# Six of eight z blocks as three rounded products, and sixteen modulation dots moved into the convolution

## What was changed

z blocks 2 to 7 become three products, as xBC has them: ScalarE writes the rounded weights (`zhi`, two buffers) and once the rounded input (`zin_hi`); GpSimd writes the rests, those of the weights in place over the ring's buffer. ScalarE rounds block j + 2 right behind taking block j out of its bank. The last two products' weights of the mixer's output now wait for the end of z blocks 6 and 7, since the new buffers lie where they are loaded to.

Sixteen modulation dots move into the convolution: instead of 8 dots at q = 1 to 7 there are now 24, one at each q from 1 to 22 and two at q = 23. The 8 dots behind the scan are gone, and one dot instead of two follows each z block. So the ring's order in the z stage becomes z0, a, z1, z2, a, z3, z4, a, z5, z6, a, z7, and two modulation blocks no longer go to `xres` and `lnb` but through the ring.

```diff
@@ -49,14 +49,15 @@
 FRONT_PARTS = 3
 ADA_TILES = PARTS * KD
 FRONT_ROWS = 3
-Z_DOTS = (2,) * 8
+Z_DOTS = (1,) * 8
 CONV_TILES = (16, 17, 18, 19, 0, 1, 2, 3, 4, 5, 6, 7, 20, 21, 8, 9, 10, 11, 12, 13, 14, 15, 22, 23)
 CONV_WITH_CTX = tuple(q for q, ct in enumerate(CONV_TILES) if ct < CTX_CT)
 OUT_BLOCKS = INNER // P // 2
-CONV_DOTS = tuple((1, m, q) for m, q in enumerate((1, 1, 2, 3, 4, 5, 6, 7)))
-HELD_GATE_ROWS = (FRONT_ROWS, FRONT_ROWS + 1)
+CONV_BLOCKS = tuple((0, FRONT_ROWS + b) for b in range(KD)) + tuple((1, b) for b in range(KD // 2))
+CONV_DOTS = tuple((l, ADA_FIRST[l] + 2 * b + j, min(2 * n + j + 1, 23)) for n, (l, b) in enumerate(CONV_BLOCKS) for j in range(2))
+CONV_LOADS = 9
 DEFERRED = 2
-SCAN_DOTS = KD - 4
+Z_SPLIT = 2
 BIG = 1.0e30
 MASKED = 2.0 ** 100
 TINY = 2.0 ** -120
@@ -192,6 +193,9 @@
     cst = sb(ctx, "constants", [P, 7, P])
     vec = sb(ctx, "channel_vectors", [P, V_COLS])
     xres = sb(ctx, "x_residual", [P, TT, D])
+    with ExitStack() as s:
+        zlo = [sb(s, f"z_weights_lo{j}", [P, 2048], F32R) for j in range(RING)]
+        zin_hi = sb(s, "z_input_hi", [P, KD, T], F32R)
     wring = [sb(ctx, f"weight_block{s}", [P, 2048]) for s in range(RING)]
     lnb = sb(ctx, "ln_gain_bias", [P, 2, D])
     gate = [sb(ctx, f"gate{j}", [P, D]) for j in range(2)]
@@ -243,6 +247,10 @@
             sb(x, "first_x_tokens", [P, 2, INNER])
             dtw_split = sb(x, "dt_weights_split", [P, KD, P], F32R)
         with ExitStack() as x:
+            sb(x, "first_x_tokens_and_output", [P, 14336])
+            zin_lo = sb(x, "z_input_lo", [P, KD, T], F32R)
+            zhi = [sb(x, f"z_weights_hi{j}", [P, 2048], F32R) for j in range(2)]
+        with ExitStack() as x:
             sb(x, "first_x_tokens_", [P, 2, INNER])
             out_w = [sb(x, f"out_weights{j}", [P, 2, D]) for j in range(2)]
             uT = sb(x, "output_input_T", [P, TT, INNER // P, P])
@@ -353,8 +361,6 @@
         hyf, hyt = (lnt[:, j, :].rearrange("p (c t) -> p c t", c=2) for j in range(2))
 
     held_rows = (gate[1][:, :], gap[:, 0:D])
-
-    held_gate_rows = [lnb, xres]
 
     def hyena_u(ct):
 
@@ -540,14 +546,12 @@
           lambda n: by_bank(("ada0", n // 2)) if n in (1, 3, 4) else by_count())
     for n in range(XBC_CT // 2):
         stage("xbc", n, [columns("m_in_blocks", INNER // BLK + CONV_TILES[2 * n] // 2)], lambda n: lo_made(2 * n + 1))
-        if 1 <= n < 5:
-            stage_ada(1, n - 1, n)
-    stage_ada(0, FRONT_ROWS + 2, FRONT_ROWS + 4)
-    ada_dots[0] += 4
-    staged = FRONT_ROWS + 4
+        for l, b in CONV_BLOCKS[n - 1:n] if 1 <= n < XBC_CT // 2 - 1 else CONV_BLOCKS[n - 1:] if n else ():
+            stage_ada(l, b, b + 1)
+    staged = FRONT_ROWS + KD
     for b in range(8):
         stage("z", b, [columns("m_in_blocks", b)], lambda n: by_bank(("z", n)))
-        upto = FRONT_ROWS + 4 + sum(Z_DOTS[:b + 1]) // 2
+        upto = FRONT_ROWS + KD + (sum(Z_DOTS[:b + 1]) + 1) // 2
         stage_ada(0, staged, upto)
         staged = upto
     stage_ada(0, staged, staged + 4)
@@ -633,6 +637,11 @@
         slot, loaded = ring.slot(n)
         eng.wait_ge(ring.loaded[slot], loaded)
         return ring.buffers[slot]
+
+    def z_slot(j):
+
+        ring, n = place["z", j]
+        return ring.slot(n)[0]
 
     def conv_tile(q):
 
@@ -703,7 +712,7 @@
         sp.dma_start(cst[:, 1:7, :], A["constants"][:, P:7 * P].rearrange("p (a b) -> p a b", a=6)).then_inc(sem("constants_in"), 16)
         sp.dma_start(aneg[:], A["m_a_log"].rearrange("o a b -> (o a b)").partition_broadcast(P)).then_inc(sem("scan_rows_in"), 16)
         sp.dma_start(dskip[:], A["m_d"].rearrange("o b -> (o b)").partition_broadcast(P)).then_inc(sem("scan_rows_in"), 16)
-        weights(7, at("ada0_rows", FRONT_ROWS + 2))
+        weights(7, at("xbc", CONV_LOADS))
         sp.wait_ge(sem("mixer_input_lo"), KD)
         for dst, src in [
             (fv[:, 0:1], A["h_f_b1"].rearrange("o f -> f o")), (fv[:, 1:2], A["h_f_b2"][0, 0:1, :].rearrange("o f -> f o")),
@@ -713,17 +722,9 @@
             sp.dma_start(dst, src).then_inc(sem("filter_network_in"), 16)
         sp.dma_start(one_or_pair, A["scan_constants"][:, 0:P]).then_inc(sem("scan_constants_in"), 16)
         sp.dma_start(sums_rest[2 * HEADS:P, :], A["scan_constants"][2 * HEADS:P, P:]).then_inc(sem("scan_constants_in"), 16)
-        sp.dma_start(xres[:], rows("ada_rows0", HELD_GATE_ROWS[1])).then_inc(sem("held_gate_rows1_in"), 16)
-        weights(at("ada0_rows", FRONT_ROWS + 2), at("z", 0))
-        sp.wait_ge(sem("x_weighted_first_used"), 2)
-        sp.dma_start(lnb[:], rows("ada_rows0", HELD_GATE_ROWS[0])).then_inc(sem("held_gate_rows0_in"), 16)
-        weights(at("z", 0), at("z", 1))
+        weights(at("xbc", CONV_LOADS), at("z", 1))
         wait_full(sp, ("S2", 1, GROUPS - 1))
-        for b in (4, 5):
-            sp.dma_start(out_w[b], rows("m_out_blocks", b)).then_inc(sem(f"out_weights{b}_in"), 16)
-        wait_full(sp, ("yoff", 1, GROUPS - 1, 1))
-        for b in (6, 7):
-            sp.dma_start(out_w[b], rows("m_out_blocks", b)).then_inc(sem(f"out_weights{b}_in"), 16)
+        sp.dma_start(out_w[4], rows("m_out_blocks", 4)).then_inc(sem("out_weights4_in"), 16)
         weights(at("z", 1), at("z", 2) + 1)
         sp.wait_ge(sem("scan_mixed"), 1)
         for b in range(OUT_BLOCKS):
@@ -731,6 +732,9 @@
                 sp.dma_start(out_w[b], rows("m_out_blocks", b)).then_inc(sem(f"out_weights{b}_in"), 16)
             if b + 3 < 8:
                 weights(at("z", b + 2) + 1, at("z", b + 3) + 1)
+        for b, j in ((6, 6), (5, 7), (7, 7)):
+            wait_full(sp, ("z", j))
+            sp.dma_start(out_w[b], rows("m_out_blocks", b)).then_inc(sem(f"out_weights{b}_in"), 16)
         sp.dma_start(xres[:], A["x"].rearrange("o (t p) d -> p (o t) d", p=P)).then_inc(sem("x_in"), 16)
         sp.wait_ge(sem("sine"), 3)
         sp.dma_start(hdram, hid[:, 0, :]).then_inc(sem("hidden_stored"), 16)
@@ -966,8 +970,30 @@
                     elif g == GROUPS - 1:
                         last.then_inc(sem("x_weighted_first_used"), 1)
 
+        def z_split_products(j, t):
+
+            tokens = slice(t * P, (t + 1) * P)
+            if t == 0:
+                pe.wait_ge(sem("z_weights_hi"), j - Z_SPLIT + 1)
+                if j == Z_SPLIT:
+                    pe.wait_ge(sem("z_input_lo"), 1)
+            b = begin(("z", j)) if t == 0 else plan(("z", j))[0]
+            for k in range(KD):
+                for n, x in enumerate((zin_hi, zin_lo)):
+                    mm(ps[b][:, t * BLK:(t + 1) * BLK], x[:, k, tokens], zhi[j % 2][:, k * BLK:(k + 1) * BLK], start=(k + n == 0), stop=False)
+            if t == 0:
+                pe.wait_ge(sem("z_weights_lo"), j - Z_SPLIT + 1)
+            lo = zlo[z_slot(j)]
+            for k in range(KD):
+                last = mm(ps[b][:, t * BLK:(t + 1) * BLK], zin_hi[:, k, tokens], lo[:, k * BLK:(k + 1) * BLK], start=False, stop=(k == KD - 1))
+            if t == TT - 1:
+                last.then_inc(full[b], 1)
+
         def z_products(j, t, k0, k1):
 
+            if j >= Z_SPLIT:
+                z_split_products(j, t)
+                return
             w = block_in(pe, place["z", j])
             b = begin(("z", j)) if t == 0 and k0 == 0 else plan(("z", j))[0]
             for k in range(k0, k1):
@@ -1465,6 +1491,13 @@
             pool.wait_ge(sem("weights_hi"), q + 1)
             wait_full(pool, ("xbc", q - 2))
             pool.tensor_tensor(wlo[q % 2][:, :, :], half_block("xbc", q), whi[q % 2][:, :, :].bitcast(F32), ALU.subtract).then_inc(sem("weights_lo"), 1)
+        pool.wait_ge(sem("z_input_hi"), 1)
+        wait_full(pool, ("S2", 1, GROUPS - 1))
+        pool.tensor_tensor(zin_lo[:, :, :], hT[:, :, T:2 * T], zin_hi[:, :, :].bitcast(F32), ALU.subtract).then_inc(sem("z_input_lo"), 1)
+        for j in range(Z_SPLIT, 8):
+            pool.wait_ge(sem("z_weights_hi"), j - Z_SPLIT + 1)
+            slot = z_slot(j)
+            pool.tensor_tensor(zlo[slot][:, :], wring[slot][:, :], zhi[j % 2][:, :].bitcast(F32), ALU.subtract).then_inc(sem("z_weights_lo"), 1)
         peer(0)
         phase_end(pool, 1)
         wait_full(pool, ("hout", 3))
@@ -1649,10 +1682,20 @@
                              scale=vec[:, V_NW + ct:V_NW + ct + 1])
                 last.then_inc(read[b], 1)
 
+        def z_weights_hi(j):
+            block = block_in(act, place["z", j])
+            if j == Z_SPLIT:
+                wait_full(act, ("yoff", 1, GROUPS - 1, 1))
+            f(zhi[j % 2][:, :], block[:, :], ACT.Copy).then_inc(sem("z_weights_hi"), 1)
+
+        act.wait_ge(sem("x_weighted_first_used"), 2)
+        f(zin_hi[:, :, :], hT[:, :, T:2 * T], ACT.Copy).then_inc(sem("z_input_hi"), 1)
         for j in range(8):
             if j >= 2:
                 act.wait_ge(sem("y_gated"), j - 1)
             copy_out(("z", j), zs[j % 2], None, ACT.Silu)
+            if Z_SPLIT <= j + 2 < 8:
+                z_weights_hi(j + 2)
             if j % 2:
 
```

(13 more changed lines are left out.)

## The program it belongs to

```python
proj = h @ w_in                       # h: 256 x 1024
z, proj = proj[..., :2048], proj[..., 2048:]
xbc = silu(conv_grid(proj[..., :3072]) + bias)   # xbc: x (2048), B (512), C (512)
dt = softplus(proj[..., 3072:] + dt_bias)
y = forward scan + backward scan + x * d_skip
u = y * silu(z)                       # then an RMS norm per group of 512
out = (u * rsqrt(mean(u * u) + eps) * norm_w) @ w_out
```

## Baseline

| | |
|---|---|
| Median of three runs | 1871.03 us |
| The profiled execution's own time | 1868.47 us |
| Span of its trace | 1866.7 us |
| TensorE matmul busy over the span | 1660.6 us (89%) |
| VectorE busy | 1447.9 us (78%) |
| ScalarE busy | 596.4 us (32%) |
| GpSimd busy | 540.4 us (29%) |
| xBC products | 36.0 to 178.1 us |
| z block 0, mixed into the scan's last step | 258.5 to 268.7 us |
| z blocks 1 to 7 | 268.9 to 323.3 us |
| output product | 324.2 to 354.2 us |
| VectorE in its 14 dots ahead of the layer norm, without a wait | 331.35 to 351.2 us |
| ScalarE rounding of one xBC weight tile (128x1024), `weights_hi` | 1.05 us |

### Its profile

One profiled execution on the slowest core, in us unless ns is written; L12 is line 12 of the kernel. 1 busy time (PEld: TensorE's weight loads), 2 busy tenths in 40 slices (PEclk: granted clock), 3 DMA queues, 4 the chain that ended last, 5 costly groups with the idle time before them and its releaser, 6 DMA issues.

```text
span 1866.7 us, 18265 instructions
## 1 busy us (share of the span) xinstructions
PE 1660.6 (89%) x5432; PEld 911.6 (49%) x5432; DVE 1447.9 (78%) x3491; ACT 596.4 (32%) x1483; POOL 540.4 (29%) x543
## 2 busy tenths in 40 slices
PE   8998999999989987989899998989999978778786
PEld 3787588545544433334333776545444423223332
DVE  6777895877678778988887799787787778777755
ACT  4564854232222223333323211122222323222221
POOL 0343000033333333333343000033333434333342
PEclk9999999999999999999999999989999999998999
DMA  8341249899999999999999676499999999999996
GB/s 354 142 142 46 113 157 366 333 349 426 418 424 426 427 426 424 387 426 422 409 421 425 270 293 237 196 416 426 426 427 409 425 427 418 426 427 413 426 426 286
DMA packets 96423, 664.34 MB, mean 356 GB/s; under 512 B 11421, under 2 KB 13438, under 8 KB 17476
## 3 DMA queue, kind: packets, MB, share of 16 engines
q0 software_dynamic: 74304, 536.90, 69.0%
q1 hardware_dynamic: 22020, 126.27, 17.5%
HBM read 662.02 MB, written 1.11 MB: 355 GB/s over the span
## 4 chain that ended last, share of the span: by engine, by line
PE 39%; DMA 24%; DVE 18%; issue 4%; ACT 1%; PEld 1%; PEldq 0%; DVEq 0%; POOL 0%; POOLq 0%; ACTq 0%
DMA expert_rows<-in_p_uv,chosen_experts 23%; PE bank L1193 22%; DVE dot_products L2580 6%; PE bank L1149 3%; PE bank L974 3%; PE bank L1051 3%; DVE silu_c_row_and_products L1928 1%; PE bank L1408 1%; ACT weight_diagonal L1751 1%; PE bank L989 1%; PE bank L1090 1%; PEld bank L1193 1%; PE bank L1230 1%; DMA expert_rows<-in_p_uv,half_row_indices 1%; PE bank L1311 1%
## 5 line engine op out<-in xcount | busy, mean ns | idle before, releaser
L1193 PE MATMUL bank<-expert_rows,weight_diagonal 128*128 128x512 f32 x2048 | 960.4, 613 | 163.7 <-ACT weight_diagonal L1751 160.5
L1458 POOL DMA_INDIRECT expert_rows<-in_p_uv,chosen_experts x508 | 479.3, 944 | 1176.7 <-PE bank L1193 770.5
L2580 DVE SCALAR_TENSOR_TENSOR dot_products<-expert_rows,bank 128x1024 f32<-128x1024 f32 x512 | 625.1, 1221 | 239.6 <-DMA expert_rows<-in_p_uv,chosen_experts 224.6
L1193 PEld LDWEIGHTS bank<-expert_rows,weight_diagonal 128*128 128x128 f32 x2048 | 381.6, 194 | 671.8 <-issue 394.7
L1751 ACT ACTIVATE weight_diagonal<-constants,expert_weights 128x128 f32<-128x128 f32 x512 | 178.2, 394 | 241.3 <-DVE expert_weights L2508 232.7
L1743 ACT ACTIVATE expert_gelu<-expert_dots 128x2 f32<-128x2 f32 x260 | 52.9, 203 | 612.8 <-DVE dot_products L2580 612.6
L1467 POOL TENSOR_TENSOR weights_lo<-weight_block,weights_hi 128x1024 fp32r<-128x1024 f32 x22 | 53.2, 2417 | 121.1 <-ACT weights_hi L1514 121.1
L934 PE MATMUL bank<-mixer_input_T_hi,weights_hi 128*128 128x512 f32 (+1 forms) x192 | 74.1, 386 | 3.8 <-DVE mixer_input_T_lo L2019 3.2
L2119 DVE SCALAR_TENSOR_TENSOR conv_work_or_state<-bank,channel_vectors,conv_work_or_state 128x252 f32<-128x252 f32 (+2 forms) x192 | 70.8, 423 | 4.1 <-ACT conv_work_or_state L1571 3.3
L934 PE MATMUL bank<-mixer_input_T_hi,weights_lo 128*128 128x512 f32 (+1 forms) x192 | 72.2, 376 | 0.0
L934 PE MATMUL bank<-mixer_input_T_lo,weights_hi 128*128 128x512 f32 (+1 forms) x192 | 72.0, 375 | 0.0
(11 more groups left out here) (340 smaller groups left out, 1923.3 us busy)
## 6 DMA issues: line engine op xcount, KB each, us to landing
weight_block<-in_ada_rows SPq DMA_DIRECT2D x22, 1024.0 KB, 6.8
weight_block<-in_m_in_blocks SPq DMA_DIRECT2D x20, 1024.0 KB, 6.4
hyena_weight_block<-in_ada_rows SPq DMA_DIRECT2D x15, 1024.0 KB, 7.2
hyena_weight_block<-in_h_in_blocks SPq DMA_DIRECT2D x12, 1024.0 KB, 6.9
weight_block<-in_wq_blocks SPq DMA_DIRECT2D x11, 1024.0 KB, 7.7
expert_rows<-in_p_uv,chosen_experts POOLq DMA_INDIRECT x508
out_weights<-in_m_out_blocks SPq DMA_DIRECT2D x6, 1024.0 KB, 7.7
weight_block<-in_ada_shift SPq DMA_DIRECT2D x4, 1024.0 KB, 12.2
```

Of the source, the lines that this page charges most:

```text
L1193: last = mm(ps[b][:, :], dg[n % DIAG][:, :], uv[slot][:, D + h * 512:D + (h + 1) * 512], start=(r == 0 and k == 0), stop=end)
L1458: pool.indirect_dma_start(uv[slot][:, :], None, A[f"p_uv{l}"], bass.IndirectOffsetOnAxis(ap=chosen[:, s_, k:k + 1], axis=0)).then_inc(uv_l ...
L2580: stt(prod[:, :], uv[slot][:, 0:D], 1.0, rows_t, ALU.mult, ALU.mult, accum_out=dots[:, s_, k + j:k + j + 1]).then_inc(sem("dots_done"), 1)
```

## On the chip

New time over old: 1.0161, so slower.

The changed kernel takes 1899.64 us (median of four runs, 1898.29 to 1901.9); the kernel before took 1871.47 us beside it. One of its four runs took 2144.2 us and is left out of the ratio, which is 1.0161, with a 95% interval of 1.0149 to 1.0174: slower by 28 us by the medians, 30 us by the ratio. That is the direction that was forecast, but 3.6 us above the upper end of the range (1896).

What follows compares the result with a forecast made beforehand. The prediction took TensorE to bound the changed stretch before, but not after, when late z loads would. Its sum was 1871 + 11 (z) + 1 (behind z) + 4 (convolution) = 1887 us; it predicted 1886 us, range 1874 to 1896.

Steps and rivals of the forecast that it cites:

- the prediction's own sum: Whole kernel: 1871 + 11 + 1 + 4 = 1887 us, while the time predicted was 1886 us.
- the z stage: z blocks: three rounds of waiting for late loads put the end of z 8 to 14 us later.
- the way behind z7: After z: first modulation block lands later, VectorE's 14 dots end with or just behind the output product; 0 to 3 us more.
- the convolution: Before the scan: VectorE busy 72.1 of 94 us, 16 more dots of 1.33 us make 93.4 us; 3 to 6 us more.
- loop of 19 to 21 us for two blocks: z blocks: dot, load, rounding, rest and 32 products in a row, where two plain blocks take about 15.5 us.
- The saving that the split products could bring: z blocks: six blocks of 5.8 us instead of 7.17 us save about 8 us, if TensorE stayed the limit.
- lower bound of 4.5: Loads of z3, z5 and z7: at least 4.5 us by estimate, 6.7 us in the median.
- three dots right ahead of the scan: End of the convolution: three of the 16 more dots, 1.33 us each, stand at the last two short tiles.
- The eight dots taken from behind the scan: Behind the scan: these dots lay beside TensorE's work, so removing them gives nothing.

## Looking back

### Why the prediction had the direction right and the size too small

The kernel became slower by 28.2 us (1871.47 to 1899.64 us), where 15 were forecast (1871 to 1886 us; the prediction's own sum gave 1887). The main cause is that the loads of z3, z5 and z7 became the slowest link of the z stage, which grew by 13.2 us. With one modulation dot behind each z block, the ring of four buffers hands the buffer for z3 over only after the dot behind z1, that for z5 after the dot behind z3, and that for z7 after the dot behind z5. Then a load of 4.7 to 4.8 us, ScalarE's rounding of 1.9 us and GpSimd's rest of 4.6 us stand in a row ahead of TensorE. When the eight dots and their four blocks were moved behind z7, so that no z load waited for VectorE, z7 ended 18.2 us earlier (326.6 us instead of 344.8), with the same split products.

This cause was forecast, and nearly in its size. What failed are the two other terms of the sum: the way behind z7 was put at 1 us (0 to 3) and measured 6.4, and the convolution was put at 4 us (3 to 6) and measured 8.2.

Point by point:

- **The z stage was forecast 8 to 14 us longer, by a loop of 19 to 21 us for two blocks. It holds.** The stage grew by 13.2 us, and the odd blocks ended 20.5 us apart. One part was not seen, the clock. Ahead of z3's last products TensorE waited 1.2 us for ScalarE, made 16 products in 2.2 us at a granted clock of 1.00, and waited 2.5 us for GpSimd; behind this wait its granted clock is 0.50, the level of 1.2 GHz. Eight products then take 2.08 us instead of 0.96, and the sixteen behind them 2.33 instead of 1.87: 1.6 us in each loop. That the load came in after 4.7 us, near the lower bound of 4.5 that the prediction estimated and not at the median of 6.7, made up for it; that the two cancelled is luck. The Trainium skill ("TensorE: Matmul & The Clock Gate", "HAM oscillation — how this bites in real kernels") describes this pattern, a wait for a load in every round of a loop, after which the products run at half clock; the trace agrees in the pattern, with 0.50 in the stretch behind the wait, though TensorE waits here for ScalarE and GpSimd.

- **The saving that the split products could bring was forecast as 8 us at most.** With the dots and their blocks behind z7, and so the z loads in time, z1 to z7 took 49.0 us (277.6 to 326.6), against 54.2 us with plain products before the change: 5.2 us. So the saving can be had, but not in the changed kernel.

- **The convolution was forecast at 3 to 6 us, by the sum of VectorE's time over the stage. This step failed, in its size and in its reason.** 8.2 us were lost. With the sixteen dots of the tiles q = 1 to 16 cut to 8 columns, the scan began no earlier (z1 at 277.55 us, 277.35 in the changed kernel); with the last five cut, z1 began at 271.43 us, 5.9 us earlier. In the kernel before, VectorE has pauses until 167.4 us, and from there it works without a pause into the scan. So a dot behind that point costs time, and it costs all of it: the five together took 5.3 us less when they were cut, and the scan's first large operation came 5.2 us earlier. The prediction counted three dots right ahead of the scan; there are five, and one of them took 1.77 us, because GpSimd was subtracting. The rest of the 8.2 us, 2.3 us, is not settled by a run. Part of it can be read. With the five dots cut, the scan's first large VectorE operation still came 1.8 us later than before the change: about 1.2 us is what the cut dots still took, and 0.6 us comes from the dot ahead of them, at 167.39 us, which took 2.38 us beside GpSimd. Besides, in 180 to 200 us the granted clock was 0.66, against 0.91 before; what this costs is not shown.

- **Behind z7, 0 to 3 us were forecast. This term was mis-sized: it is 6.4 us.** The mechanism was right: the output product's last weights wait for z7, SyncE issues in order, and x and the modulation blocks queue up behind them. But the late dots cost more than their own lateness. TensorE's output product ended 1.9 us later behind z7 than before, because it waited 1.66 us in its middle for modulation columns that these dots make. VectorE's dots ended 1.0 us behind the product. Then the two halves of the layer norm's input, of which one had been done beside TensorE before, stood one behind the other, 2.1 us. And after this wait of 3.3 us TensorE's granted clock was 0.50, and the way from its first transposes to the first query product took 3.7 us instead of 2.2. With x and two modulation blocks issued ahead of the wait for z7, the way from z7 to the first query product was 36.8 us again, as before the change, and the kernel took 1892.46 us.

- **The eight dots taken from behind the scan were forecast to give nothing. That agrees with the traces**: TensorE paces the stretch of z block 0 in both, and z0 and z1 both start 8.2 us later than before.

- **What no term held was GpSimd's hold on VectorE.** With two dots behind the even z blocks, the release of z3's buffer should have come early; the second dot started 1.2 us into GpSimd's subtraction and took 5.34 us instead of 1.22, so the load left at the same time as in the changed kernel (286.52 against 286.85 us), and the kernel only fell to 1894.83 us. In the changed kernel, too, the dots of the convolution took 1.46 us in the mean instead of 1.22, but all except the last few hid in VectorE's pauses; in the loop over z3, z5 and z7 the dots ran beside no subtraction, so the chain of waits passes no held operation there. The Trainium skill ("SBUF — State Buffer", "Who interferes with whom") states that a VectorE instruction with two SBUF inputs contends with a GpSimd instruction that reads SBUF, and that the one that comes second is blocked. The trace agrees: the dot ended 1.1 us after GpSimd (286.48 against 285.39 us), while the multiply-adds of the convolution, which read a bank and one tile in SBUF, kept their 0.39 to 0.49 us.

The three parts, 8.2, 13.2 and 6.4 us, make 27.9 us. With plain z products and the rest as in the changed kernel the time was 1883.79 us: about 16 us go with the split, and 12 to 14 us stay without it, 6.9 of them ahead of z1 and 4.5 behind z7.

### What to carry to other kernels

When work is inserted between a load and its use, look at what releases the buffer of that load: here a faster product was worth nothing while its operand's buffer was given back by an engine two steps behind. Extra work beside a saturated engine was not free or dear by its sum over a stage, but by whether it stood behind the last pause of its engine; move it ahead of that point. And in a queue that issues in order, a transfer that must wait for a late event belongs behind all those that need not.

### What the runs showed of the hardware that was not expected

Several VectorE operations from SBUF that started during a GpSimd subtraction ended only after it, small ones too: a `tensor_scalar` on 128x2 elements took 4.53 us instead of 0.17, a dot of 128x8 took 0.71 instead of 0.15 us. It is not so for all: a reciprocal of 128x2 elements took 0.17 us in the middle of a subtraction (313.98 us, in the run with the dots behind z7), and so did not wait. The other way round, GpSimd's subtraction of 128x2048 took 5.42 us when it started 0.16 us behind a dot, and 4.55 to 4.63 us in the other five blocks of the changed kernel.

The late loads of z blocks, of 1 MB each, came in 4.64 to 4.86 us after their issue, in the changed kernel and in five of the experiments; the median of the z loads in the kernel before was 6.7 us.
